# Stick-breaking values as high and low halves, with the projections on three banks

## The edit

Values of the stick-breaking heads are stored as high and low fp32r halves (`VS`, 64 columns each, side by side for one head); ScalarE writes the high, VectorE the low one at the eviction. The weights are split likewise: ScalarE takes the exponential twice, once to fp32r and once to fp32, and GpSimd subtracts. The one fp32 product of a tile becomes two fp32r products, one for each head, into banks 7 and 3; each gives four blocks (high or low value in rows 0 to 63 or 64 to 127, high or low weight in the first or second 130 columns), and VectorE adds the four when a pair is done (`y_of`, six operations in place of two copies). Since bank 3 is taken, the projections from the third stick-breaking key block on turn over banks 0 to 2, starting again at 0. The two half-blocks of a value projection's weights are both awaited, and each bank is finished before the next is begun; the first half-block's slot has no parts and the second has eight. The value product moves ahead of the scores within a step. Not shown: the new buffers `WX` and `YT`, the semaphores, and a smaller scratch for dynamic DMA.

```diff
@@ -187,7 +187,13 @@
         KB = [sbuf(two, f"K{i}", [P, 2, S], f32r) for i in range(4)]
-        VB = [sbuf(two, f"V{i}", [P, KT, 2 * P]) for i in range(2)]
+        four = ExitStack()
+        VS = [sbuf(four, f"VS{i}", [P, KT, NPAIR // 2, 2 * P], f32r) for i in range(2)]
+        four.close()
+        VB = []
+        for i in range(2):
+            VB.append(sbuf(two, f"V{i}", [P, KT, 2 * P]))
+            sbuf(two, f"V{i}_upper", [P, KT, 2 * P])
@@ -312,7 +321,7 @@
                 halves = [m for m in range(n + 1) if SLOTS[m][0] == "V" and SLOTS[m][3] == 0]
-                return (p_half, len(halves)) if i == 0 else (p_mm, group_of[n, 3] + 1)
+                return (p_half, len(halves)) if i == 0 and SLOTS[n][1] == "d" else (p_mm, group_of[n, 3] + 1)
             if kind in ("Q", "gate"):
@@ -342,25 +351,28 @@
         groups, group_of = [], {}
-        turn = 0
+        turn, turns, sb_from = 0, 4, SLOTS.index(("K", "s", 2))
         for n, s in enumerate(SLOTS[:FIRST_OUT]):
+            if n == sb_from:
+                turn, turns = 0, 3
             if s[0] == "K":
                     group_of[n, c] = len(groups)
-                    groups.append(("K", s[1], s[2], c, (turn + c) % 4))
+                    groups.append(("K", s[1], s[2], c, (turn + c) % turns))
                 turn += 2
                     group_of[n, b] = group_of[n - 1, b] = len(groups)
-                    groups.append(("V", s[1], s[2], b, (6, 7, 4, 5)[b] if s[1:3] == ("d", 0) else (turn + b) % 4))
+                    groups.append(("V", s[1], s[2], b, (6, 7, 4, 5)[b] if s[1:3] == ("d", 0) else (turn + b) % turns))
+                turn += 4
             elif s[0] == "diff_out":
                     group_of[n, c] = len(groups)
-                    groups.append(("diff_out", None, 2 * s[1] + c, 0, (turn + c) % 4))
+                    groups.append(("diff_out", None, 2 * s[1] + c, 0, (turn + c) % turns))
                 turn += 2
                 group_of[n, 0] = len(groups)
-                groups.append((s[0], s[1], s[-1], 0, turn % 4))
+                groups.append((s[0], s[1], s[-1], 0, turn % turns))
                 turn += 1
@@ -400,12 +412,16 @@
             in_reach = sum(1 for m in SPLIT if m < n + RAW_A)
-            his, los = split_to(min(done_or_begun + PAIRS - 1, in_reach, SPLIT.index(LAST_VALUE) + 1))
+            whole = SLOTS[n][:2] == ("V", "s")
+            held = whole and SLOTS[n][3]
+            his, los = split_to(min(done_or_begun + PAIRS - 1 - held, in_reach, SPLIT.index(LAST_VALUE) + 1))
             steps.extend(his)
                 los = []
-            parts = 4 if kind in "KV" and n > 1 else 1
+            parts = 8 * SLOTS[n][3] if whole else 4 if kind in "KV" and n > 1 else 1
+            if not parts:
+                steps.extend(los)
             for part in range(parts):
@@ -419,7 +435,9 @@
                     late.append(group_of[n, part // 2])
-                elif kind == "V" and SLOTS[n][3] == 1:
+                elif whole and part % 2:
+                    late.append(group_of[n, part // 2])
+                elif kind == "V" and not whole and SLOTS[n][3] == 1:
                     late.append(group_of[n, part])
@@ -562,6 +580,13 @@
+        def value_his(u, k):
+
+            return VS[u][:, k, :, :].rearrange("p a (r s c) -> p (a r) s c", r=2, s=2)[:, :, 0, :]
+
+        def value_los(u, k):
+            return VS[u][:, k, :, :].rearrange("p a (r s c) -> p (a r) s c", r=2, s=2)[:, :, 1, :]
+
         def sb_view(b):
@@ -700,9 +725,11 @@
                             k = 2 * part + x
-                            last = act.activation(VB[i][:, k, :], PS[:, b, x * 256:(x + 1) * 256], ACT.Copy,
-                                                  scale=rr[:, 2, k:k + 1])
-                        last.then_inc(p_evv, 1)
+                            to, got = VB[i][:, k, :], PS[:, b, x * 256:(x + 1) * 256]
+                            if fam == "s":
+                                to, got = value_his(i, k), got.rearrange("p (h c) -> p h c", h=4)
+                            last = act.activation(to, got, ACT.Copy, scale=rr[:, 2, k:k + 1])
+                        last.then_inc(v_hi if fam == "s" else p_evv, 1)
                     elif kind == "Q":
@@ -773,15 +800,13 @@
                         act.wait_ge(b_ar, x + 1)
+                        act.activation(WX[:, x % 3, 0, :], WF[:, x % 3, :], ACT.Exp).then_inc(b_wh, 1)
+                        act.wait_ge(b_wh, x + 1)
                         act.activation(WF[:, x % 3, :], WF[:, x % 3, :], ACT.Exp).then_inc(b_we, 1)
                         act.activation(AB[:, x % 2, :], AB[:, x % 2, :], ACT.Ln, bias=1.0).then_inc(b_ln, 1)
-
-                def y_last():
-                    act.wait_ge(b_av, NT)
-                    act.activation(Y[0:64, NH + NPAIR - 1, :], PS[0:64, 7, 0:Q], ACT.Copy).then_inc(b_yl, 1)
@@ -918,6 +943,14 @@
                     if kind == "V":
+                        if fam == "s":
+                            dve.wait_ge(v_hi, 4 * i + part + 1)
+                            for x in range(2):
+                                k = 2 * part + x
+                                got = PS[:, b, x * 256:(x + 1) * 256].rearrange("p (h c) -> p h c", h=4)
+                                last = dve.scalar_tensor_tensor(value_los(i, k), got, rr[:, 2, k:k + 1],
+                                                                value_his(i, k).bitcast(f32), ALU.mult, ALU.subtract)
+                            last.then_inc(p_evv, 1)
                         return
@@ -1024,14 +1057,19 @@
+                def y_of(p):
+                    for r in range(2):
+                        b = (7, 3)[r]
+                        dve.tensor_reduce(YT[0:64, 0, :], PS[64:P, b, 0:2 * Q].rearrange("p (a q) -> p q a", a=2),
+                                          AX.X, ALU.add).then_inc(b_y1, 1)
+                        dve.wait_ge(b_y1, 2 * p + r + 1)
+                        dve.tensor_tensor(YT[0:64, 1, :], PS[0:64, b, Q:2 * Q], YT[0:64, 0, :], ALU.add).then_inc(b_y2, 1)
+                        dve.wait_ge(b_y2, 2 * p + r + 1)
+                        last = dve.tensor_tensor(Y[64 * r:64 * r + 64, NH + p, :], PS[0:64, b, 0:Q], YT[0:64, 1, :],
+                                                 ALU.add)
+                    last.then_inc(b_y, 1)
+
                 def sb(s):
-                    if 0 <= s - 3 < NT and tiles[s - 3][1] == 0:
-                        p = tiles[s - 3][0]
-                        dve.wait_ge(b_av, s - 2)
-                        for r in range(2):
-                            last = dve.tensor_copy(Y[64 * r:64 * r + 64, NH + p, :],
-                                                   PS[64 * r:64 * r + 64, 7, r * Q:(r + 1) * Q])
-                        last.then_inc(b_y, 1)
                     if 0 <= s + 3 < NT:
@@ -1056,6 +1094,9 @@
                                           ALU.subtract).then_inc(b_ar, 1)
+                    if 0 <= s - 2 < NT - 1 and tiles[s - 2][1] == 0:
+                        dve.wait_ge(b_av, s - 1)
+                        y_of(tiles[s - 2][0])
                     if 0 <= s + 2 < NT:
@@ -1205,7 +1246,14 @@
-                run = {"zero_q": zero_q, "final": final}
+                def sb(s):
+                    if 0 <= s - 1 < NT:
+                        x = s - 1
+                        pool.wait_ge(b_we, x + 1)
+                        pool.tensor_tensor(WX[:, x % 3, 1, :], WF[:, x % 3, :], WX[:, x % 3, 0, :].bitcast(f32),
+                                           ALU.subtract).then_inc(b_wl, 1)
+
+                run = {"zero_q": zero_q, "sb": sb, "final": final}
                 for step in steps:
@@ -1260,8 +1308,24 @@
                     if part == 0:
+                        if s[:2] == ("V", "s"):
+                            wait_weights(pe, n - 1)
                         wait_weights(pe, n)
-                    if kind == "K":
+                    if s[:2] == ("V", "s"):
+                        g = group_of[n, part // 2]
+                        if part % 2 == 0:
+                            wait_bank(pe, g)
+                        for kh in range(2):
+                            w = w_view(n - 1 + kh, 4)
+                            for k in range(4):
+                                for i, j in ((0, 0), (0, 1), (1, 0)):
+                                    last = pe.matmul(PS[:, groups[g][4], part % 2 * 256:(part % 2 + 1) * 256],
+                                                     HT[:, j, 4 * kh + k, part * P:(part + 1) * P], w[:, i, k, :],
+                                                     start=part % 2 == 0 and kh == 0 and k == 0 and i == j,
+                                                     stop=kh == 1 and k == 3 and i == 1, skip_group_check=True)
+                        if part % 2:
+                            last.then_inc(p_mm, 1)
+                    elif kind == "K":
                         c, kh = divmod(part, 2)
@@ -1414,6 +1478,22 @@
```

(44 more changed lines are left out.)

## The computation

```python
z = jnp.einsum('bqhd,bkhd->bhqk', qb, kb).astype(jnp.float32) * scale
causal = kpos[None, :] < qpos[:, None]
log_beta = jax.nn.log_sigmoid(z)
log_keep = jnp.where(causal, jax.nn.log_sigmoid(-z), 0.0)
after = lax.cumsum(log_keep, axis=3, reverse=True) - log_keep
w = jnp.where(causal, jnp.exp(log_beta + after), 0.0)
outs.append(jnp.einsum('bhqk,bkhd->bqhd', w, vb.astype(jnp.float32)))
```

## The kernel as it stood

| | |
|---|---|
| median of 3 runs | 451.34 us (451.25 to 451.69) |
| profiled execution | 450.89 us, span 449.2 us |
| PE busy | 438.9 us (98% of the span) |
| DVE busy, ACT busy, POOL busy | 235.0, 183.8, 13.5 us |
| L1443, value products | 64 passes (two for each fp32 product), 19.2 us busy |
| L1291, value projections | 768 products, 96.8 us busy |
| L649, ACT, high half of a weight block | 1057 ns each |
| L864, DVE, low half of a weight block | 1218 ns each |
| L1057, L957: DVE on 260 and on 130 columns | 424 ns, 286 to 291 ns each |
| granted clock of the cores | 0.996 to 0.998 |

### One profiled run, no edit

One profiled execution on the slowest core, in us unless ns is written; L12 is line 12 of the kernel. 1 busy time (PEld: TensorE's weight loads), 2 busy tenths in 40 slices (PEclk: granted clock), 3 DMA queues, 4 the chain that ended last, 5 costly groups with the idle time before them and its releaser, 6 DMA issues.

```text
span 449.2 us, 7998 instructions; the slowest of 8 cores (445.9 to 449.2 us)
## 1 busy us (share of the span) xinstructions
PE 438.9 (98%) x3160; PEld 404.7 (90%) x3160; DVE 235.0 (52%) x558; ACT 183.8 (41%) x377; POOL 13.5 (3%) x26
## 2 busy tenths in 40 slices
PE   6999999999999999999999999999999999999994
PEld 6789997799977999888999999999999999999993
DVE  1794715754134440266855767633217565556554
ACT  3973423323324223346445634413255434443444
POOL 1014000100000010000000000000000000000001
PEclk9999999999999999999999999999999999999998
DMA  7982040240101100220400199978999999999401
GB/s 192 352 274 77 1 142 0 95 165 24 48 0 48 47 2 1 95 93 1 154 37 1 31 314 316 359 251 254 263 331 300 287 306 316 314 317 329 170 1 47
DMA packets 21476, 71.34 MB, mean 159 GB/s; under 512 B 2424, under 2 KB 3868, under 8 KB 21440
## 3 DMA queue, kind: packets, MB, share of 16 engines
q1 hardware_dynamic: 21152, 70.32, 47.8%
q10 hardware_dynamic: 288, 0.52, 0.5%
HBM read 70.31 MB, written 0.52 MB: 158 GB/s over the span
## 4 chain that ended last, share of the span: by engine, by line
PE 95%; DMA 2%; ACT 1%; DVE 1%; SPq 0%; issue 0%; DVEq 0%
PE PS L1291 20%; PE PS L1272 15%; PE PS L1316 10%; PE PS L1494 9%; PE PS L1507 9%; PE PS L1531 7%; PE PS L1245 4%; PE PS L1473 3%; PE PS L1443 3%; PE PS L1358 3%; PE PS L1431 3%; DMA XT<-in_xt 2%; PE PS L1414 2%; PE PS L1458 2%; PE PS L1389 2%; PE PS L1306 2%
## 5 line engine op out<-in xcount | busy, mean ns | idle before, releaser
L1291 PE MATMUL PS<-WA,HT 128*128 128x256 f32 x768 | 96.8, 284 | 0.0
L1291 PEld LDWEIGHTS PS<-WA,HT 128*128 128x128 f32 x768 | 93.0, 188 | 1.9 <-issue 1.2
L1272 PE MATMUL PS<-HT,WA 128*128 128x512 f32 x288 | 70.9, 398 | 0.0
L1272 PEld LDWEIGHTS PS<-HT,WA 128*128 128x128 f32 x288 | 53.1, 188 | 12.8 <-issue 0.7
L1531 PE MATMUL PS<-WA,GH 128*128 128x512 f32 x132 | 35.5, 407 | 0.0
L649 ACT ACTIVATE WA<-RA 128x1024 fp32r<-128x1024 f32 x20 | 21.1, 1057 | 32.2 <-DMA RA<-in_weights 11.8
L1494 PEld LDWEIGHTS PS<-H,RBW 128*128 128x128 f32 x256 | 31.1, 190 | 1.3
L1494 PE MATMUL PS<-H,RBW 128*128 128x130 f32 x256 | 31.3, 275 | 0.0
L1507 PE MATMUL PS<-H,RBW 128*128 128x128 f32 x256 | 31.2, 275 | 0.0
L1316 PEld LDWEIGHTS PS<-HQ,RA 128*128 128x128 f32 x256 | 30.2, 190 | 0.5
L1316 PE MATMUL PS<-HQ,RA 128*128 128x130 f32 x256 | 30.6, 274 | 0.0
(11 more groups left out here) (157 smaller groups left out, 650.2 us busy)
## 6 DMA issues: line engine op xcount, KB each, us to landing
RBW<-in_weights SPq DMA_DIRECT2D x72, 512.0 KB, 6.6
RA<-in_weights SPq DMA_DIRECT2D x48, 512.0 KB, 5.3
XT<-in_xt SPq DMA_DIRECT2D x7, 512.0 KB, 11.3
RA<-in_weights SPq DMA_DIRECT2D x4, 256.0 KB, 9.2
XO<-in_xt SPq DMA_DIRECT2D x1, 520.0 KB, 12.1
BT<-in_rel_win SPq DMA_DIRECT2D x1, 512.0 KB
GF<-in_norm_final_g SPq DMA_DIRECT2D x1, 512.0 KB, 8.0
XT<-in_xt ACTq DMA_DIRECT2D x1, 256.0 KB, 6.2
```

The costliest lines, as they stand in the source:

```text
L1272: last = pe.matmul(bank(groups[g][4]), w[:, i, k, :], HT[:, j, k, c * 512:(c + 1) * 512], start=k == 0 and i == j, stop=k == KT - 1 and i ...
L1291: last = pe.matmul(PS[:, groups[g][4], x * 256:(x + 1) * 256], HT[:, j, 4 * kh + k, kt * P:(kt + 1) * P], w[:, i, k, :], start=kh == 0 and ...
```

## Forecast, written ahead of the run

TensorE, busy without a gap, was taken to bound the stage; -6.4 + 2.8 + 3.8 + 1.3 = +1.5 us, with 452.6 us predicted, range 449.0 to 455.0 us (faster 0.27, within 0.2% 0.18, slower 0.55).

## On the chip

Change in run time: +1.4%.

| | before | after |
|---|---|---|
| median | 451.44 us (451.25 to 451.69, 4 runs) | 457.93 us (456.79 to 459.07, 4 runs) |
| ratio to before | | 1.0137 (95% interval 1.0118 to 1.0156) |
| span of the profiled execution | 449.2 us | 456.1 us |
| spans of the 8 cores | 445.9 to 449.2 us | 450.3 to 456.1 us |
| mean granted clock of the 8 cores | 0.996 to 0.998 | 0.987 to 0.997 |

The kernel is 6.5 us slower, where +1.2 us was forecast, and it lies outside the range. The repeats also spread more (2.3 us against 0.4 us), and so do the cores of one execution.

What follows compares the result with a forecast made beforehand.

Steps and rivals of the forecast that it cites:

- The saving at the value products: Stick-breaking tiles: two fp32r products of about 0.24 us replace 0.44 us of fp32 passes, saving 32 x 0.20 = 6.4 us.
- three doubled steps: Steps where the prefix product already starts as its argument lands; they were to keep 0.2 us each.
- The wait at the third key block: Bank 0's eviction stands behind a VectorE chain ending near 185.1, but TensorE wants it at 182.25: about 2.8 us lost.
- The waits at diff_out: Second group awaits VectorE's TD copy: about 0.45 us in two slots, 2.9 us in one with Y's operations; together 3.8 us.
- GpSimd's subtraction and the second exponential: They lengthen the way to the value product, now earlier in the step; subtraction about 0.7 us, cost some 0.05 us in 14 steps.
- the 0.05 us a step: Claimed loss in each of 14 steps from the second exponential and GpSimd's subtraction ahead of the value product.
- 6.6 us of new waits: TensorE's two forecast bank waits: 2.8 us before the third key block and 3.8 us at diff_out.

## Review

### Why the prediction was wrong

The change takes the fp32 product of weights and values (one of 128 by 260 columns for each of 32 tiles, recorded as two matmuls) and replaces it by two fp32r products of high and low halves; for that it takes a PSUM bank from the projections, and gives VectorE, ScalarE and GpSimd more to do. The prediction summed four terms to +1.5 us, which from 451.3 us makes 452.9 us, and named 452.6 us with a range of 449.0 to 455.0 us. The kernel went from 451.4 to 457.9 us.

**The main cause of the slowdown.** The two long waits that the bank turns put into TensorE's queue, one before the third key block and one at diff_out (the output projection of the differential attention), and the half clock behind them. With both waits repaired and nothing else changed the kernel took 449.1 us, 8.8 us less. Those split into 5.8 us of waiting (extra products that kept TensorE busy in the waits left the kernel at 454.9 us) and 3.0 us of clock (457.9 against 454.9 us). The waits had been forecast; of the 5.3 us by which the forecast missed, the clock's 3.0 us are the largest part.

**The saving at the value products (forecast 32 x 0.20 us, less 0.6 us in three doubled steps): right.** A gate step runs 2.87 us from suffix product to suffix product where it took 3.07 us before, and a step with 24 value-projection products 3.92 us in place of 4.11 us. A doubled step (two tile steps with no projection between) still takes 1.26 us against 1.28 us, since its prefix product waits for its argument either way.

**The wait at the third key block (forecast 2.8 us): right.** The turn of banks gave this block the bank of the Q block just before it, whose reading on VectorE comes behind a chain that starts when the value projection ends. The key block started 4.4 us behind the start of the Q block, where the forecast had 4.6 us (its links, added up, give 4.4). The records show 2.48 us idle, and the first suffix product of the stage comes 2.76 us later behind that Q block than before on core 0, whose clock held. With the turn restarted at 1 the kernel took 454.3 us.

**The waits at diff_out (forecast 3.8 us): right in kind, short by 0.5 us.** With two banks a slot out of three, the second group waits for a copy that VectorE does a slot later, and once the six operations that gather Y stand before it. Counted by the suffix products of core 0, against an undisturbed step of 2.87 us, the three slots lose 3.09, 0.62 and 0.62 us, 4.3 us in all, though the records show 2.83 + 2 x 0.36 us idle. With diff_out read right behind its products the kernel took 452.3 us.

**GpSimd's subtraction and the second exponential (forecast 0.7 us over 14 steps): wrong in place, and near in size by luck.** The subtraction takes 0.75 us as estimated, but the gate steps take the free-running 2.87 us. The cost stands in one step, that of the first value product: 4.16 us on core 0, where the next such step takes 3.87 us, so 0.3 us. On core 6 it is 4.63 us, so 0.8 us, with 0.49 us recorded as a wait for the subtraction: ScalarE had stood 5.1 us for a weight block's load, and the exponentials come behind that in its queue. No row had carried the 0.05 us a step.

**What the sum left out without the clock: 1.4 us.** The step that begins the third pair of heads needs the last value block. Its low halves are written on VectorE, behind the gathering of Y for the pair before, and land 0.1 us before the product starts; the trace has 1.17 us idle, put down to "issue", and the step takes 4.28 us in place of 2.87 us (core 0):

```profile
259.03 0.87 DVE L951 SCALAR_TENSOR_TENSOR VS<-PS,rr,VS 128x256 fp32r<-128x256 f32 x2
...
260.00 0.48 PE L1492 MATMUL PS<-WX,VS 128*128 128x260 f32 x2 [1.17 <-issue]
```

The prediction has no term for it. This is read from the trace; no run moved that work.

Added up at full clock: -6.4 + 0.6 + 2.8 + 4.3 + 1.4 + 0.3 = +3.0 us. Core 0, whose clock held, took 3.1 us longer through the stage than before. So the sum of the terms was short by about 1.5 us. With the clock held up by extra products the kernel took 454.9 us, which is still inside the range, by 0.1 us.

**The step that failed: a wait was priced at its length.** The prediction counted 6.6 us of new waits in a queue that had been full, and put what the clock does behind them at nothing, without a reason. The runs showed 3.0 us in its place (457.9 against 454.9 us). Before, every slice of the clock row but the last was 9 and TensorE never stopped in this stage, so none of the rows it used carries a price for it. In the changed kernel the granted clock is 0.50, the lower level of 1.2 GHz, from 288.2 to 294 us on the slowest core, behind a wait of 2.8 us; the 8 recorded matmuls behind the wait took 2.10 us, against 1.16 us behind the same wait on core 0, whose clock held. The Trainium skill, TensorE: Matmul & The Clock Gate, Part 1: The HAM clock gate, states that the gate drops TensorE to half rate after idleness, and that what it watches by runs freely, so that one kernel differs from run to run. The trace agrees on the first, and shows the second from core to core: waits of the same 2.48 us were followed by slow products on five cores and not on three, waits of 2.83 us on four cores and not on four. Since the chip's time is that of its slowest core, what befalls each core by itself becomes a cost in every execution measured: the slowest core's mean granted clock was 0.986 to 0.989 in all four. On the slowest core of the traced one the clock took 3.8 us of the stage, 1.6 us behind the first wait and 2.2 us behind the second.

**The range** reached to 455.0 us because it treated the bank waits as uncertain in size. They came out close to the forecast (2.8 and 4.3 us at full clock, against 2.8 and 3.8 us); the risk lay in a term that was missing.

### What to carry to other kernels

In a kernel whose TensorE never stops, price each new wait twice: its length, and the half clock that can follow it; on 8 cores the slowest one has likely drawn it. When a PSUM bank is taken from a rotation, go through the remaining turn and ask for each bank which engine reads it last and what now stands in that engine's queue before the read, most of all where the turn restarts; here a 0 in place of a 1 cost 3.7 us, and reading two results a step earlier gave 5.6 us (the clock's part included in both). Compare steps of a pipeline start to start: the recorded idle time was below the true loss at every wait here (0.36 us recorded, 0.62 us lost).

### What the runs showed of the hardware

A wait does not have to be long for the clock to fall: 2.48 us of idle time was enough on five of eight cores, while the waits of 1.2 us and less in this stage were followed by full speed on all of them. Nor does the length alone decide: in the kernel before, core 5 stood 2.21 us near the start of its span (until 9.90 us), and in the run with extra products in the two long waits core 3 stood 2.48 us there (until 9.55 us), and both were granted 1.00 before and after. On the slowest core of the changed kernel the lower level cost 1.6 us behind the first wait. Behind the second it cost 2.2 us. That is less than the 2.9 us that half speed takes away between 288.2 and 294 us, since one of the later waits, worth 0.6 us from start to start, fell away.

GpSimd and VectorE got into each other's way in some steps. Timeline of the changed kernel:

```profile
255.75 0.75 POOL L1253 TENSOR_TENSOR WX<-WF,WX 128x260 fp32r<-128x260 f32 x1 [1.08 <-ACT WF L805]
255.85 0.79 DVE L1088 TENSOR_SCALAR AB<-ZC 128x260 int32<-128x260 int32 x1
```

The absolute value (L1088) takes 0.30 us alone and never over 0.30 us before the change, here 0.79 us, ending 0.14 us after GpSimd's subtraction. The other way round, the subtraction of GpSimd that began with a 1.22 us subtraction of VectorE at 210.4 us took 1.82 us in place of 0.75 us. The Trainium skill, GPSIMD Engine Reference, 1. Specifications, has GpSimd's memory interface shared with VectorE, with contention where VectorE runs in a 2-port mode or reads two operands from SBUF; VectorE's subtraction of the weights reads two operands from SBUF and its row agrees. The absolute value has one; that it ran in such a mode is not shown, only that it was slow beside GpSimd. None of this reached TensorE's queue in the gate steps, which kept their 2.87 us.
